# A mixing stage written out in full: gate panels three blocks ahead, the RNN's panel ahead of the attention's, five places for weights

## The chip, the cores and the metric

The kernel runs on one core of a Trainium2 chip. The metric is the device time of one execution in microseconds (us), taken as the median of several runs. The engines are TensorE (PE in the rows; PEld is its weight load), VectorE (DVE), ScalarE (ACT), GpSimd (POOL) and SyncE (SP), which issues most DMAs.

## The reference, cut to what matters

One layer of a hybrid encoder on 1024 prompt tokens and 128 sample tokens, together 1152. The mixer has a forgetting attention with output `o_a` and a gated recurrence (RG-LRU) with output `o_b`. Their outputs are projected, gated and summed:

```python
q, k, v, fl, xb, gb = jnp.split(h @ p['w_in'], SPLITS, axis=-1)
o_a = fox_attention(q, k_all, v_all, logf_all, P)
o_b, new_buf, h_last = rglru_branch(xb, gb, conv_buf, h0, p)
g_a, g_b = jnp.split(jax.nn.sigmoid(h @ p['w_gate'] + p['b_gate']), 2, axis=-1)
mix = g_a * (o_a @ p['w_pa']) + g_b * (o_b @ p['w_pb'])
x = x + g1[:, None, :] * (mix @ p['w_out'])
```

Inside `rglru_branch`, per channel: a convolution of width 4, two block-diagonal products with sigmoids (`r` and `i`), `a = exp(...)`, a square root, a linear scan, and the product with `gelu(gb)`. After the mixer stands a mixture of 32 experts. The line of `mix` is the stage that changes; the end of the recurrence is what stands right ahead of it. Everything is float32.

## The kernel before, in words

The program has three blocks with a barrier between them; the change is in the second. In it every engine has its own list of instructions, executed in the order in which it is written, and semaphores tie the lists together. No scheduler moves anything.

Every large product is done in three passes: a float32 operand is split into a high part (ACT copies it into a rounded type, `wm_hi`, `oa_hi`, `ob_hi`) and a low part (`lo_of`, the difference, on DVE or POOL: `wm_lo`, `oa_lo`, `ob_lo`). `product3` then issues for each of 8 slices of the inner dimension three matmuls (hi x lo, lo x hi, hi x hi), 24 in all. 24 matmuls that give 128 channels of 384 tokens are called a panel here.

**The end of the recurrence.** The 1024 RNN channels go in 8 steps of 128. In `step(new, old)` PE projects the new step's `xb` and `gb` (3 panels each) and makes the `gates` of the old one: products for the three thirds of the tokens, which ACT turns into `r` and `i` (L1201, L1202). ACT follows with Exp (L1207), Tanh (L1211) and Sqrt (L1213), DVE with the chain of `recur`: L1473, L1475, then after the square root L1478, the scan L1489, and L1495, which writes the branch's output `obT`. The last step (number 7) has no new step beside it: `step(None, (CH // 2 - 1, 1))`. Then PE turns the last states (8 small transposes, L1819), ACT copies them out (L1258) and issues four DMAs.

**The mixing stage.** The 1152 tokens go in 3 groups of 384, and in each group the 1024 channels in 8 blocks of 128, so 24 blocks. The changed kernel numbers them x = 0 to 23 through all groups, and so does this text. A block is 4 panels, q = 0 to 3: gate a, gate b (inputs `h_hi`, `h_lo`), attention (`oa_hi`, `oa_lo`), RNN (`ob_hi`, `ob_lo`). Each q has its own place `wm[q]` for weights, 4 KB of high and 4 KB of low part in each partition, the low part over the raw weights. SP loads a place (`panel`, L945, 512 KB) as soon as PE is done with it; ACT splits off the high part (L1251) and DVE the low part (L339). ACT makes the sigmoids of the gates (L1271), DVE multiplies the two projections by them (L1525), POOL adds the two products (L1063) and stores the block to `mix_d`. The blocks run in hardware loops (`Fori`) of two blocks a turn.

At the start of each group SP loads the group's 384 columns of the attention's output from memory (`group`, L949, 1536 KB) into `oa`, once the previous group's last attention panel is done, since `oa` and its low part are one place. ACT (L1289, L1292) and DVE split `oa` and the group's columns of `obT`, in four pieces each.

Of the kernel before, what the change touches and what calls it, by code (L numbers as in the profile page):

```python
# [62 lines left out]
def trunk(nc, a, o):  # L63

    (y_p, y_s, k_p, v_p, lf_p, cv_p, h_p, k_s, v_s, lf_s, cv_s, h_s) = o
    with ExitStack() as ctx:
# [69 lines left out]
        kTs = sb("kTs", [P, CH, SMP])  # L136
# [68 lines left out]
        Fp, onesw = (t[:].rearrange("p c n -> p (c n)")[0:H, :] for t in (qTs, kTs))  # L205
# [45 lines left out]
        wm = [view(WR, 2048 * q, CH, P) for q in range(4)]  # L251
        wmh = [part(f"wm_hi{q}", "weights", 2048 * q + 1024, CH, P) for q in range(4)]
        wml = [part(f"wm_lo{q}", "weights", 2048 * q, CH, P) for q in range(4)]
# [4 lines left out]
        BANK = (0, 2, 1, 3)  # L258
        sg = [[view(mixtmp, 1536 * s + NG * k, NG) for k in range(2)] for s in range(2)]
        tm = [[view(mixtmp, 1536 * s + NG * (2 + k), NG) for k in range(2)] for s in range(2)]  # L260
# [546 lines left out]
        with nc.Block() as block:  # L807
# [3 lines left out]
            def _(e):  # L811
# [131 lines left out]
                def panel(n, m, q):  # L943
                    w, off = ((w_gate, 0), (w_gate, D), (w_pa, 0), (w_pb, 0))[q]
                    e.dma_start(wm[q], w[:, :, bass.ds(m * P + off, P)]).then_inc(sem(f"wm_in{q}"), 16)  # L945
# [4 lines left out]
                for q, s in enumerate(("xb_mm", "gb_mm")):  # L950
                    e.wait_ge(sem(s), CH * 3)
                    panel(0, 0, q)
                for j in range(2):
                    e.wait_ge(sem(f"y_made{j}"), CH // 2)
                    e.wait_ge(sem(f"tails{j}"), CH)
                for q in (2, 3):
                    panel(0, 0, q)
                    if q == 2:
                        group(0)
                for n in range(G3):  # L960
                    if n:
                        for q in range(4):
                            e.wait_ge(sem(f"wm_mm{q}"), n * CH)
                            panel(n, 0, q)
                            if q == 2:
                                group(n)

                    def panels4(m):
                        for q in range(4):
                            e.wait_ge(sem(f"wm_mm{q}"), n * CH + m)  # L970
                            panel(n, m, q)
                    early = ((G1, 2), (A2, 4), (B2, 3)) if n == G3 - 1 else ()
                    if early:
# [3 lines left out]
                    for m, (dst, piece) in enumerate(early, 1):  # L977
                        panels4(m)
                        mod_load(e, dst, piece, "early_in")
                    with e.Fori(1 + len(early), CH) as m:  # L980
                        panels4(m)
# [4 lines left out]
            def _(e):  # L986
# [69 lines left out]
                pads(CH // 2 - 1, 1)  # L1056

# [15 lines left out]
            def _(e):  # L1073
# [140 lines left out]

                def step(new, old, more=True):

                    if new:
# [11 lines left out]
                        if more:  # L1229
                            split_x(0, m + 1)  # L1230
                    if old:
                        gates(*old)
                    if new:
# [4 lines left out]
                        if more:  # L1238
                            split_x(1, m + 1)
                e.wait_ge(sem("bw_zero2"), 2)  # L1240
# [7 lines left out]
                def split_m(q, m):  # L1248

                    e.wait_ge(sem(f"wm_in{q}"), m * 16 + 16)  # L1250
                    act(wmh[q], wm[q], ACT.Copy).then_inc(sem(f"wm_hi{q}"), 1)  # L1251
                split_m(0, 0)
                split_m(1, 0)
# [1288 lines left out]
```

## Time and profile before

| | |
|---|---|
| median of 3 runs | 2313.45 us (2309.19 to 2314.59) |
| the profiled execution | 2317.18 us |
| its span, first to last instruction | 2315.5 us |
| PE busy | 2035.9 us, 88% of the span |
| DVE, ACT, POOL busy | 1292.4, 1080.3, 359.2 us |
| mean granted TensorE clock | 0.941 of full |

The rows further below are from this one execution. A timeline row is: start, duration, engine, line, operation, output<-inputs, count, and in brackets how long the engine had been idle before it and who released it. A row of the view by stretches is: the stretch, its length, then for PE, PEld, DVE, ACT, POOL the busy time and in parentheses the instructions, then the granted clock (1.00 is 2.4 GHz, 0.50 is 1.2 GHz), the share of the DMA engines, and GB/s. A DMA row is: what, who issued it, how many, KB each, us from issue to landing. Line numbers are those of the kernel before.

### The profile page before, as it was taken

The page shows a single profiled execution, that of the slowest core. Times are in us where ns is not written, and L with a number is a line of the kernel's source. Part 1 is how long each engine was busy: PE and PEld are TensorE (multiplying, and loading weights), DVE is VectorE, ACT ScalarE, POOL GpSimd, SP SyncE. Part 2 cuts the span into 40 slices and gives each one's busy share as a digit, 9 for nine tenths or more (in the row PEclk, how much of TensorE's full clock was granted, in tenths as well). Part 3 has the DMA queues.
Part 4 walks back from the last instruction along what each step waited for, and adds up shares of the span by engine and source line. Part 5 has one row for each costly group of instructions (what it writes and reads, how often), then busy time and mean ns, then how long its engine had stood idle before and what let it go on. Part 6 is the DMA issues. An engine that isn't in the chain of part 4 may idle for free. (4 is left out here: it accounts for less than half of the span.)

```text
span 2315.5 us, 30794 instructions
## 1 busy us (share of the span) xinstructions
PE 2035.9 (88%) x11801; PEld 1740.2 (75%) x11801; DVE 1292.4 (56%) x1732; ACT 1080.3 (47%) x1408; POOL 359.2 (16%) x277
## 2 busy tenths in 40 slices
PE   5997999999776899987999999696699999999960
PEld 2886777777534799977999999585588888888850
DVE  3522555555533345554343433434688888888857
ACT  3322344444323355564343332222378787777843
POOL 2000000000001122200101010231022122222214
PEclk9998999999978999998999999897699999999985
DMA  6222111112267411115454674433499999999955
GB/s 247 92 82 71 56 57 57 57 57 93 62 229 251 131 39 39 39 29 155 140 165 132 204 189 122 143 118 136 161 372 387 371 376 381 390 378 381 379 215 200
DMA packets 247444, 415.70 MB, mean 180 GB/s; under 512 B 23687, under 2 KB 187143, under 8 KB 221730
## 3 DMA queue, kind: packets, MB, share of 16 engines
q1 hardware_dynamic: 234402, 383.23, 48.0%
q0 software_dynamic: 11008, 24.20, 2.8%
q10 hardware_dynamic: 1920, 6.70, 0.7%
q8 instruction: 76, 1.25, 0.2%
q14 instruction: 38, 0.31, 0.0%
HBM read 382.65 MB, written 45.66 MB: 185 GB/s over the span
## 5 line engine op out<-in xcount | busy, mean ns | idle before, releaser
L339 DVE TENSOR_TENSOR ew_lo<-region,ew_hi 128x2048 fp32r<-128x2048 f32 x192 | 432.9, 2287 | 34.6 <-ACT ew_hi L2059 33.5
L2059 ACT ACTIVATE ew_hi<-region 128x2048 fp32r<-128x2048 f32 x192 | 368.3, 1919 | 121.6 <-DMA region<-in_w 120.1
L339 DVE TENSOR_TENSOR wm_lo<-weights,wm_hi 128x1024 fp32r<-128x1024 f32 x96 | 117.4, 1225 | 231.9 <-ACT wm_hi L1251 231.9
L2471 PE MATMUL PS<-ew_lo,xT_hi 128*128 128x512 f32 x512 | 203.4, 397 | 10.7 <-issue 10.4
L1251 ACT ACTIVATE wm_hi<-weights 128x1024 fp32r<-128x1024 f32 x96 | 101.7, 1061 | 236.9 <-DMA weights<-in_w_gate 112.1
L2473 PE MATMUL PS<-ew_hi,xT_hi 128*128 128x512 f32 x512 | 200.8, 392 | 0.0
L2472 PE MATMUL PS<-ew_hi,xT_lo 128*128 128x512 f32 x512 | 200.2, 391 | 0.0
L1334 DVE CUSTOM_DVE_ANT_0 region<-PS,region 128x896 f32<-128x896 f32 (+7 forms) x128 | 91.9, 755 | 156.4 <-PE PS L1572 156.4
L1095 ACT ACTIVATE region<-region,small 128x896 f32<-128x896 f32 (+7 forms) x128 | 98.9, 772 | 128.6 <-DVE small L1334 128.6
L346 PE MATMUL PS<-h_lo,wx_hi 128*128 128x384 f32 x384 | 133.6, 348 | 3.1 <-POOL wx_lo L339 3.1
L346 PE MATMUL PS<-h_lo,wm_hi 128*128 128x384 f32 x384 | 129.2, 336 | 1.4 <-issue 1.4
L347 PE MATMUL PS<-h_hi,wx_lo 128*128 128x384 f32 x384 | 129.3, 337 | 0.0
L348 PE MATMUL PS<-h_hi,wx_hi 128*128 128x384 f32 x384 | 129.3, 337 | 0.0
L347 PE MATMUL PS<-h_hi,wm_lo 128*128 128x384 f32 x384 | 129.0, 336 | 0.0
L348 PE MATMUL PS<-h_hi,wm_hi 128*128 128x384 f32 x384 | 128.9, 336 | 0.0
L2471 PEld LDWEIGHTS PS<-ew_lo,xT_hi 128*128 128x128 f32 x512 | 96.9, 189 | 33.0 <-issue 13.5
L2473 PEld LDWEIGHTS PS<-ew_hi,xT_hi 128*128 128x128 f32 x512 | 96.7, 189 | 20.7
L2472 PEld LDWEIGHTS PS<-ew_hi,xT_lo 128*128 128x128 f32 x512 | 96.9, 189 | 19.4
L2497 PE MATMUL PS<-ew_lo,hhT_hi 128*128 128x512 f32 x256 | 103.4, 404 | 6.1 <-DVE ew_lo L339 6.1
L1953 POOL DMA_INDIRECT weights<-h_d,rows x32 | 68.2, 2131 | 252.3 <-PE PS L2464 204.9
L1958 POOL DMA_INDIRECT y_d<-weights,dest x32 | 65.3, 2040 | 266.6 <-ACT weights L2082 266.6
L2499 PE MATMUL PS<-ew_hi,hhT_hi 128*128 128x512 f32 x256 | 100.9, 394 | 0.0
(377 smaller groups left out, 4815.6 us busy)
## 6 DMA issues: line engine op xcount, KB each, us to landing
region<-in_w SPq DMA_DIRECT2D x192, 1024.0 KB, 8.1
weights<-in_w_gate SPq DMA_DIRECT2D x48, 512.0 KB, 4.2
region<-in_w_mod SPq DMA_DIRECT2D x20, 1024.0 KB, 6.6
weights<-in_w_in SPq DMA_DIRECT2D x36, 512.0 KB, 3.9
weights<-in_w_pa SPq DMA_DIRECT2D x24, 512.0 KB, 3.8
weights<-in_w_pb SPq DMA_DIRECT2D x24, 512.0 KB, 3.8
region<-y_d SPq DMA_DIRECT2D x18, 512.0 KB, 6.7
region<-F_d SPq DMA_DIRECT2D x16, 512.0 KB, 5.9
```

Source lines behind the costliest of these rows:

```text
L339: return eng.tensor_tensor(lo, x, hi.bitcast(F32), ALU.subtract)
L346: mm(out, lh(c), rl(c), start=c == 0, stop=False)
L347: mm(out, ll(c), rh(c), start=False, stop=False)
L348: last = mm(out, lh(c), rh(c), start=False, stop=c == CH - 1)
L1095: act(sP[g % 2][hh][:, 0:n], sP[g % 2][hh][:, 0:n], ACT.Exp, scale=-1.0, bias=mn[:, u:u + 1], accum_out=ls[:, u:u + 1]).then_inc(sem(f"exp ...
L1251: act(wmh[q], wm[q], ACT.Copy).then_inc(sem(f"wm_hi{q}"), 1)
L2059: act(ewh[u], ew[u], ACT.Copy).then_inc(sem(f"eu_hi{u}"), 1)
L2471: mm(out, lh(c), ewl[u][:, c, :], start=first and c == 0, stop=False)
L2472: mm(out, ll(c), ewh[u][:, c, :], start=False, stop=False)
L2473: last = mm(out, lh(c), ewh[u][:, c, :], start=False, stop=end and c == 3)
L2497: mm(out, hhTh[:, c, :], ewl[u][:, q, :], start=c == 0, stop=False)
L2499: last = mm(out, hhTh[:, c, :], ewh[u][:, q, :], start=False, stop=c == 3)
```

## The change

The mixing stage is no longer a loop. A list `mix_order` names all 96 panels in PE's order, and each engine's list is written from it. Six gate panels (of blocks 0, 1, 2) come first; then, for each block x: the RNN's panel of x, both gate panels of x + 3, the attention's panel of x. The first six gate panels are put among the last step of the recurrence: on PE one before the last step's first two `gates`, two between these and the third, three behind it. The places for weights are now five (`kTs` with a part of `region4` is number 4): 0, 1 and 4 in turn for the first six panels, later one each for RNN, attention and the two gates. POOL splits the low parts of panels 0, 1, 2, 4, 5, 6, DVE all others. Sigmoids have four places in turn, and the gated products lie in `kTs` and `qTs`.

```diff
+        LEAD = 3
+        XS = G3 * CH
+        mix_order = [("gate", x, q) for x in range(LEAD) for q in range(2)]
+        for x in range(XS):
+            mix_order.append(("ob", x, 1))
+            if x + LEAD < XS:
+                mix_order += [("gate", x + LEAD, 0), ("gate", x + LEAD, 1)]
+            mix_order.append(("oa", x, 0))
+        first_slots = (0, 1, 4, 0, 1, 4)
+        mix_slot = [first_slots[k] if k < 2 * LEAD else {"ob": 0, "oa": 1, "gate": 2 + q}[kind] for k, (kind, x, q) in enumerate(mix_order)]
...
@@ SyncE
+                def panel_in(k):
+                    kind, x, q = mix_order[k]
+                    if mix_turn[k]:
+                        e.wait_ge(sem(f"wm_mm{mix_slot[k]}"), mix_turn[k])
...
                 def group(n):
+                    if n:
+                        e.wait_ge(*panel_used(mix_place["oa", n * CH - 1, 0]))
+                    else:
+                        for j in range(2):
+                            e.wait_ge(sem(f"y_made{j}"), CH // 2)
+                            e.wait_ge(sem(f"tails{j}"), CH)
+                        e.wait_ge(sem("wm_mm4"), 2)
                     e.dma_start(oa, oa_d.rearrange("(c p) t -> p c t", p=P)[:, :, n * NG:(n + 1) * NG]).then_inc(sem("oa_in"), 16)
+                for k in range(2 * LEAD):
+                    panel_in(k)
+                for x in range(XS):
+                    panel_in(mix_place["ob", x, 1])
+                    if x % CH == 0 and x:
+                        group(x // CH)
+                    if x == 0:
+                        panel_in(mix_place["oa", x, 0])
+                    if x + LEAD < XS:
+                        for q in range(2):
+                            panel_in(mix_place["gate", x + LEAD, q])
+                    if x == 0:
+                        group(0)
+                    else:
+                        panel_in(mix_place["oa", x, 0])
...
@@ GpSimd
+                for k in (0, 1, 2, 4, 5, 6):
+                    split_m(k)
@@ ScalarE, in the last step that still has a new one
                         if more:
                             split_x(0, m + 1)
+                        else:
+                            split_m(0)
...
                             split_x(1, m + 1)
+                        else:
+                            split_m(1)
@@ ScalarE, last step of the recurrence and mixing
+                put_gate(0)
+                split_m(2)
+                e.wait_ge(sem("scan"), CH - 1)
+                last_gates(0)
+                last_gates(1)
+                put_gate(1)
+                split_m(3)
+                last_gates(2)
...
+                split_ob(0)
+                split_m(7)
+                for k in range(2 * LEAD, len(mix_order)):
+                    kind, x, q = mix_order[k]
+                    if k + 2 < len(mix_order):
+                        split_m(k + 2)
+                    if kind == "gate":
+                        put_gate(k)
+                    if (kind, q) == ("gate", 0) and x % CH == LEAD:
+                        split_oa(x // CH)
+                    if kind == "oa" and x % CH == CH - 1 and x + 1 < XS:
+                        split_ob(x // CH + 1)
@@ TensorE
-                step(None, (CH // 2 - 1, 1))
+                panel(0)
+                gates(CH // 2 - 1, 1, 0)
+                gates(CH // 2 - 1, 1, 1)
+                panel(1)
+                panel(2)
+                gates(CH // 2 - 1, 1, 2)
+                for k in range(3, 2 * LEAD):
+                    panel(k)
+                e.wait_ge(sem("h_cp"), 2 * CH)
...
+                for k in range(2 * LEAD, len(mix_order)):
+                    panel(k)
```

DVE's list has the same shape as ACT's: `split_m(k + 2)`, then for a projection the product with the sigmoid, then the pieces of `oa` or `ob`.

SP at the change from the first group to the second, before: two gate panels of the new group, an attention panel, then the group's `oa`, then the RNN's panel.

```order
L945 DMA weights<-in_w_gate 128x8x128 x2
L945 DMA weights<-in_w_pa 128x8x128
L949 DMA region<-oa_d 128x8x384
L945 DMA weights<-in_w_pb 128x8x128
L980 UNCONDITIONAL_BRANCH
```

The same place in SP's list of the changed kernel: the load of `oa` stands ahead of the gate panels of block 11.

```order
L978 DMA weights<-in_w_pa 128x8x128
L978 DMA weights<-in_w_pb 128x8x128
L988 DMA region<-oa_d 128x8x384
L978 DMA weights<-in_w_gate 128x8x128 x2
L978 DMA weights<-in_w_pa 128x8x128
```

The load of `oa` has moved from behind the two gate panels to ahead of them.

ACT at the same change of group, before (`wm_hi_65` to `wm_hi_68` are the high parts of places 0 to 3):

```order
L1251 ACTIVATE wm_hi_65<-weights 128x1024
L1271 ISA
L1271 ACTIVATE mixtmp<-PS,pT 128x384
L1251 ACTIVATE wm_hi_66<-weights 128x1024
L1251 ACTIVATE wm_hi_67<-weights 128x1024
L1294 REGISTER_ALU
L1294 COMPARE_AND_BRANCH
L1289 ACTIVATE oa_hi<-region 128x768 x4
L1292 ACTIVATE ob_hi<-region 128x768 x4
```

ACT there in the changed kernel (`wm_hi_66` is now place 0, for the RNN, `wm_hi_67` place 1, for the attention, `wm_hi_68` and `wm_hi_69` the two gates):

```order
L1251 ACTIVATE wm_hi_67<-weights 128x1024
L1295 ACTIVATE mixtmp<-PS,pT 128x384
L1251 ACTIVATE wm_hi_66<-weights 128x1024
L1295 ACTIVATE mixtmp<-PS,pT 128x384
L1251 ACTIVATE wm_hi_68<-weights 128x1024
L1351 ACTIVATE ob_hi<-region 128x768 x4
L1251 ACTIVATE wm_hi_69<-weights 128x1024
L1251 ACTIVATE wm_hi_67<-weights 128x1024
L1295 ACTIVATE mixtmp<-PS,pT 128x384
L1341 ACTIVATE oa_hi<-region 128x768 x4
```

The pieces of `ob` now stand directly behind the split of place 2, which holds gate a of block 11, and the pieces of `oa` three splits later.

DVE there in the changed kernel (`wm_lo_74` and `wm_lo_72` are the low parts of gate b and of the attention's panel; `kTs` and `qTs` take the gated products):

```order
L1591 TENSOR_TENSOR qTs<-PS,mixtmp 128x384
L362 TENSOR_TENSOR ob_lo<-region,ob_hi 128x2x384 x4
L362 TENSOR_TENSOR wm_lo_74<-weights,wm_hi_69 128x1024
L1591 TENSOR_TENSOR kTs<-PS,mixtmp 128x384
L362 TENSOR_TENSOR wm_lo_72<-weights,wm_hi_67 128x1024
L362 TENSOR_TENSOR oa_lo<-region,oa_hi 128x768 x4
```

DVE's pieces of `ob` stand behind the product of block 7, and that behind the low part of block 11's gate a; in the kernel before the pieces of `oa` and `ob` stood together.

ACT at the end of the recurrence, in the changed kernel, from the Exp of the last step on (`wm_hi_67` belongs to panel 4, `wm_hi_70` to panel 5, L1295 makes a sigmoid of a gate):

```order
L1316 ACTIVATE weights<-weights,sp 128x1152
L1318 ACTIVATE weights<-weights,small 128x1152
L1251 ACTIVATE wm_hi_67<-weights 128x1024
L1321 ACT_TABLE_LOAD
L1321 ACTIVATE weights<-weights 128x1152
L1251 ACTIVATE wm_hi_70<-kTs 128x1024
L1295 ACT_TABLE_LOAD
L1295 ACTIVATE mixtmp<-PS,pT 128x384 x2
L1251 ACTIVATE wm_hi_66<-weights 128x1024
```

In the kernel before Exp, Tanh and Sqrt stood here alone, with the state copy L1258 right behind them.

## Rows read from the trace of the kernel before

**Rows 1.** Stretches in the mixing stage: within a group, and across a change of group.
```profile
1100.00:1120.00 20.00, 20.00 (x117) 20.00 (x117) 7.49 (x8) 7.03 (x8) 2.70 (x4) 1.00 0.49 141
...
1180.00:1200.00 20.00, 19.35 (x112) 19.03 (x111) 13.97 (x17) 11.90 (x15) 1.57 (x2) 1.00 0.70 214
```
**Rows 2.** Timeline of PE, from the last projection to block 1.
```profile
1017.14 2.74 PE L1750 MATMUL PS<-region,weights 128*128 128x384 f32 x8
...
1024.92 2.93 PE L1750 MATMUL PS<-region,weights 128*128 128x384 f32 x4 [5.04 <-ACT weights L1202]
...
1029.21 0.66 PE L346 MATMUL PS<-h_lo,wm_hi 128*128 128x384 f32 x1 [1.36 <-issue]
...
1040.20 1.05 PE L1819 MATMUL PS<-ident,hc 128*36 128x128 f32 x8 [0.64 <-DVE hc L1492]
...
1053.70 0.66 PE L346 MATMUL PS<-oa_lo,wm_hi 128*128 128x384 f32 x1 [12.45 <-DVE oa_lo L339]
...
1074.01 0.33 PE L346 MATMUL PS<-oa_lo,wm_hi 128*128 128x384 f32 x1
...
1078.17 0.33 PE L346 MATMUL PS<-ob_lo,wm_hi 128*128 128x384 f32 x1
```
**Rows 3.** Waits of PE from 1060 to 1470 us: total, times, longest.
```profile
PE PS L346 <- DVE wm_lo L339: 3.2, 3, 1.8
```
**Rows 4.** Stretches right after PE's two long pauses.
```profile
1029.20:1033.00 3.80, 3.79 (x12) 3.80 (x13) 1.34 (x1) 3.68 (x4) 0.00 (x0) 0.50 0.00 0
...
1053.70:1057.30 3.60, 3.60 (x12) 3.60 (x13) 3.60 (x5) 3.60 (x6) 0.00 (x0) 0.55 0.43 109
```
**Rows 5.** Timeline of ACT over the last two steps of the recurrence.
```profile
1002.32 1.28 ACT L1201 ACT_TABLE_LOAD   x1 [0.78 <-PE PS L1750]
...
1009.08 0.58 ACT L1201 ACTIVATE weights<-PS,pT 128x384 f32<-128x384 f32 x1 [3.46 <-PE PS L1750]
...
1017.91 1.25 ACT L1237 ACTIVATE region<-PS 128x384 f32<-128x384 f32 x3
1019.04 1.07 ACT L1251 ACTIVATE wm_hi<-weights 128x1024 fp32r<-128x1024 f32 x1
...
1030.37 1.26 ACT L1207 ACTIVATE weights<-weights,sp 128x1152 f32<-128x1152 f32 x1
...
1032.99 1.28 ACT L1213 ACT_TABLE_LOAD   x1
1034.29 1.17 ACT L1213 ACTIVATE weights<-weights 128x1152 f32<-128x1152 f32 x1
1041.35 1.02 ACT L1258 ACTIVATE qTs<-PS 36x1024 f32<-36x1024 f32 x1 [5.89 <-PE PS L1819]
```
**Rows 6.** Timeline of DVE: pieces of the first group, and a panel's low part and product.
```profile
1052.60 3.56 DVE L339 TENSOR_TENSOR oa_lo<-region,oa_hi 128x768 fp32r<-128x768 f32 x4 [4.85 <-ACT oa_hi L1289]
...
1183.19 1.23 DVE L339 TENSOR_TENSOR wm_lo<-weights,wm_hi 128x1024 fp32r<-128x1024 f32 x1 [2.27 <-ACT wm_hi L1251]
1184.33 0.55 DVE L1525 TENSOR_TENSOR mixtmp<-PS,mixtmp 128x384 f32<-128x384 f32 x1
```
**Rows 7.** The same kind of low part on POOL (tile wx_lo): min, median, max in ns.
```profile
L339 POOL TENSOR_TENSOR wx_lo<-weights,wx_hi x16: 2337/2526/3462, 779.5 to 993.5; 128x1024 fp32r<-128x1024 f32 x16
```
**Rows 8.** Timeline of SP at the change from group 0 to group 1.
```profile
1178.20 0.37 SPq L945 DMA_DIRECT2D weights<-in_w_pa  x1
1178.61 0.58 SPq L949 DMA_DIRECT2D region<-oa_d  x1
1182.36 0.37 SPq L945 DMA_DIRECT2D weights<-in_w_pb  x1
```
**Rows 9.** DMA issues: those at 1178.6 and 1182.4, and a gate panel at 1044.0.
```profile
region<-oa_d SPq DMA_DIRECT2D x1, 1536.0 KB, 7.7
...
weights<-in_w_pb SPq DMA_DIRECT2D x1, 512.0 KB, 5.6
...
weights<-in_w_gate SPq DMA_DIRECT2D x1, 512.0 KB, 11.2
```
**Rows 10.** DMA issues of the whole execution: panels of the gates.
```profile
weights<-in_w_gate SPq DMA_DIRECT2D x48, 512.0 KB, 4.2
```

More of the change, by code:

```diff
@@ L249, in trunk @@
         sp8 = sb("sp8", [P, CH])
-        wm = [view(WR, 2048 * q, CH, P) for q in range(4)]
-        wmh = [part(f"wm_hi{q}", "weights", 2048 * q + 1024, CH, P) for q in range(4)]
-        wml = [part(f"wm_lo{q}", "weights", 2048 * q, CH, P) for q in range(4)]
+        kT_lo = nc.alloc_sbuf_tensor_at("kT_lo", [P, D], F32R, offset=at["kTs"])[:, :].rearrange("p (c n) -> p c n", c=CH)
+        wm = [view(WR, 2048 * s, CH, P) for s in range(4)] + [kTs]
+        wmh = [part(f"wm_hi{s}", "weights", 2048 * s + 1024, CH, P) for s in range(4)] + [part("wm_hi4", "region4", 8 * D, CH, P)]
+        wml = [part(f"wm_lo{s}", "weights", 2048 * s, CH, P) for s in range(4)] + [kT_lo]
         oa = view(R4, 0, CH, NG)
@@ L975, in _ @@
                         e.dma_start(wo[0], w_out[:, :, 0:512]).then_inc(sem("early_in"), 16)
                         e.wait_ge(sem("mod_st"), 16 * 8)
[L977 to L981, printed above, removed]
+                    if x in early:
+                        mod_load(e, *early[x], "early_in")
@@ L1213, in gates, with split_m @@
                     act(rr, rr, ACT.Sqrt).then_inc(sem("root"), 1)
+                def split_m(k):
+                    e.wait_ge(sem(f"wm_in{mix_slot[k]}"), mix_turn[k] * 16 + 16)
+                    act(wmh[mix_slot[k]], wm[mix_slot[k]], ACT.Copy).then_inc(sem(f"wm_hi{mix_slot[k]}"), 1)
                 def step(new, old, more=True):
@@ L1263, in _, with split_oa @@
                 e.dma_start(cv_s[0].rearrange("b k d -> (b k) d"), hrow[12:36, :]).then_inc(sem("hc_out"), 16)
[L1264 to L1285 removed]
+                def split_oa(n):
                     e.wait_ge(sem("oa_in"), n * 16 + 16)
@@ L1547, in _ @@
                         lo_of(nc.vector, obl[:, c:c + 2, cols], obT[:, c:c + 2, cols], obh[:, c:c + 2, :]).then_inc(sem("ob_lo"), 1)
-                    last = n == G3 - 1
-                    with e.Fori(0, CH // 2 - last) as i:
-                        for j in range(2):
-                            chunk(n, i, j)
-                chunk(G3 - 1, CH // 2 - 1, 0)
-                chunk(G3 - 1, CH // 2 - 1, 1, False)
+                split_m(3)
+                recur(CH // 2 - 1, 1)
+                split_ob(0)
+                split_m(7)
+                for k in range(2 * LEAD, len(mix_order)):
+                    kind, x, q = mix_order[k]
+                    if k + 2 < len(mix_order):
+                        split_m(k + 2)
+                    if kind != "gate":
+                        gated(k)
+                    if (kind, q) == ("gate", 0) and x % CH == LEAD:
+                        split_oa(x // CH)
+                    if kind == "oa" and x % CH == CH - 1 and x + 1 < XS:
+                        split_ob(x // CH + 1)
             @block.tensor
@@ L1822, in _ @@
[L1822 to L1831 removed]
+                    xh, xl = {"gate": (hTh[:, :, cols], hTl[:, :, cols]), "oa": (oah, oal), "ob": (obh, obl[:, :, cols])}[kind]
@@ L1832, in trunk @@
+                e.wait_ge(sem("h_cp"), 2 * CH)
+                for jj in range(2):
+                    e.wait_ge(sem(f"tails{jj}"), CH)
+                for c in range(CH):
+                    last = tr(PS[0:36, 6 + c // 4, (c % 4) * P:(c % 4 + 1) * P], hc[:, c, :], ident[:])
+                last.then_inc(sem("hc_ps"), 1)
+                for k in range(2 * LEAD, len(mix_order)):
+                    panel(k)
         clear_semaphores()
```

213 lines of the change are left out of this document (96 added, 117 removed).

## The prediction

> **What bounds the kernel now.** I read the view by stretches first, then PE's timeline where the stretches show holes, then ACT, DVE and SP there, and last the times to landing. Within a group of the mixing stage PE is busy for all of 20 us and ACT and DVE for about 7 each [rows 1]: PE is the bound, the others only have to be in time. A panel takes 1078.17 - 1074.01 = 4.16 us [rows 2]; 96 panels make 399.4 us, and the change takes none away. So it can only win or lose in PE's pauses. There are two kinds.
> - The end of the recurrence: PE pauses 5.04, 1.36, 0.64 and 12.45 us [rows 2] and then 1.8 us more [rows 3], and after both long pauses it runs at 1.2 GHz for 3.6 to 3.8 us [rows 4].
> - The two changes of group: of the 3.2 us in three waits the longest, 1.8, lies at the start, so 1.4 us are left for both [rows 3]. That is little, though the load of `oa` is issued at 1178.61 and lands 7.7 us later [rows 8, 9]: the two gate panels of the new group, 8.3 us, lie over it.
>
> **The end of the recurrence, part by part.** I walk it in the clock of the profiled execution. What is compared is the start of the eighth panel, 1078.17 before [rows 2]: behind it both kernels have 89 panels, counting this one, to go.
> - The first split, of panel 0's weights, now stands ahead of ACT's gates of step 6. Its load leaves when the projection of `xb` ends, about 1001.0, takes 4.2 us [rows 10] and the split 1.07 [rows 5], so ACT goes on at 1006.3 in place of 1002.32 [rows 5]. The gates' first pair (table load 1.28 and two sigmoids of about 0.5) is ready at 1008.7. PE needed it at about 1007.5, since ACT's third pair, released by PE's next gates, starts at 1009.08 [rows 5]. Everything up to the Gelu comes 1.2 us later: a loss of 1.2, contained in the walk.
> - Gelu then ends at 1020.4 (17.91 + 1.25 + 1.2), and panel 0 runs from there to 1024.6 where PE paused 5.04 us. The gates' four products take 2.74 us [rows 2], to 1027.4. Panel 1's weights are issued at 1018.5, land at 1022.7, are split by ACT to 1023.8 and by POOL in 2.5 us [rows 7], to 1026.3: in time. Panels 1 and 2 follow to 1035.7, the third gates (half of 2.74) to 1037.1, panel 3 to 1041.3.
> - ACT makes the last sigmoids to 1038.3, then a table load and Exp, 2.54, and Tanh, 1.3, to 1042.1; only then the split of panel 4, to 1043.2, and POOL's part, to 1045.7 or, at POOL's longest of 3.46, 1046.7 [rows 5, 7]. PE has waited since 1041.3. I take 1046.2, a new pause of 4.9 us. The square root (1.28 + 1.17, [rows 5]) and panel 5's split end by 1046.7, POOL by 1050: in time. Panels 4 and 5 end at 1054.5, or 1056.1 with a stretch at 1.2 GHz. Such a stretch held 12 matmuls in 3.6 us [rows 4], where 4.16 / 24 = 0.173 each would be 2.1: it costs 1.6 us. I count it, since the 5.04 us pause brought it too.
> - The 8 transposes (1.05, [rows 2]) end at 1057.1. The state copy takes 1.02 [rows 5], four DMA issues on ACT some 1.3, an estimate from the 0.3 to 0.6 of SP's [rows 8]; then come the first piece of `ob` on ACT (about 0.8, by 3.56 / 4 on DVE), DVE's 0.89, and 0.2 of handing over [rows 6]. PE starts the RNN's panel of block 0 at 1061.5: a second new pause, 4.4 us. With 1.6 us of slow clock it ends at 1067.3. The attention's load is no longer on this path: it leaves at 1056 and is wanted only 8.3 us after 1067.
>
> So the eighth panel starts at 1067.3, a gain of 10.9 us. Without any slow stretch it is 14; with both slow for twice as long, and POOL always at its longest, about 7. Behind this point the panels run as before: a load is issued when its place is free, one panel later it has landed (4.2 us), and two are left for 1.07 and 1.23 us of splitting [rows 5, 6, 10].
>
> **The changes of group.** This is the part that decides. `group(n)` waits for the attention's panel of the group's end, block 7 (15), as it must, since `oa` lies in the place that this panel reads. But in SP's list it now stands ahead of the gate panels of block 11 (19), so these are not asked for before that panel ends, at T, although their places are free 8.3 us and 4.2 us earlier. In ACT's list the split of that gate panel (`split_m(k + 2)`) stands directly ahead of the pieces of `ob` for the new group (`split_ob`), and PE's next panel, the RNN's of block 8 (16), needs the first of these pieces. So PE waits, and with it everything, for: the load of `oa`, then the load of a gate panel that it does not need yet, then two splits. Nothing covers it: the gates that were done three blocks ahead are behind PE, and the next gate panels are the ones being waited for.
> - Landing. Before, an attention panel and `oa`, 2 MB together, were issued at 1178.20 and 1178.61 with nothing in flight, and `oa` landed at 1186.3, 8.1 us after the first [rows 8, 9]. The panel issued at 1182.36, behind `oa`, landed at 1188.0, after it [rows 8, 9]. Now it is `oa` and a gate panel, 2 MB again: the gate panel lands at T + 8.1. Bounds: if it overtook `oa`, it would take 4.2 us [rows 10] after 0.6 of issue, T + 4.8; the worst row is a gate panel that landed 11.2 us after its issue, third behind `oa` [rows 9], T + 11.8. I take 8.1, by the row with the same bytes.
> - Then ACT's split, 1.07; DVE's low part and the product of block 7, 1.23 and 0.55 less 0.1 of overlap (ACT's first piece of `ob` is ready in this time); DVE's first piece, 0.89, and 0.2 of handing over: 3.9 us [rows 5, 6]. PE pauses 12.0 us.
> - After it comes a stretch at 1.2 GHz, as after 12.45 us [rows 2, 4]: 1.6 us.
>
> 13.6 us twice is 27.2. The pieces of `oa` come from ACT while PE is at gate b of block 11 and are in time.
>
> The Trainium skill, "DMA: Bandwidth & Descriptors", section "Queues, rings and completion order", says that each DMA engine consumes descriptors in ring order, but that "completion is **not FIFO per issuing engine**". The first half is what [rows 8, 9] show, a panel landing 1.7 us after the `oa` ahead of it. By the second half, a gate panel that overtakes, the sum would be the third case below; no row here shows one.
>
> **The sum.** -10.9 (start) - 1.4 (the old waits go into the new ones) + 27.2 = +14.9 us. The stage's tail is the same: product, POOL's add, store, barrier. Against the profiled execution, 2317.18 (span 2315.5 and 1.7 around it), that gives 2332.1. This execution was 3.7 above the median of the runs, so for a median I say 2313.45 + 14.9 = 2328.4 us.
>
> **The rivals.** 0.3%, 7 us, is about what a measurement of this kernel can tell from no change.
> 1. The forecast: the load of `oa` ahead of gate panels costs 13.6 us twice. Chance 0.76. Its own range is +5 to +24: the landing between T + 6 and T + 10, the slow stretches absent or doubled.
> 2. The change does what it says: the three blocks of gates ahead cover both group changes, and the start's gain stays. For it: after the last gates PE would have work if the pieces of `ob` stood ahead of the split. Against it: the lists of SP and ACT in the order shown. It would give -10.9 - 1.4 = -12.3, 2301.2 us; chance 0.06.
> 3. The gate panel overtakes `oa`. Pause 4.8 + 3.9 = 8.7, with 1.6 of slow clock 10.3, twice 20.6: +8.3, 2321.8 us. Chance 0.10; with it goes a start that gains 14, which can bring it inside 7 us.
> 4. Steady starvation: every panel waits a little, because loads are asked for in a fixed order and near the end 2 MB of `w_out` and three modulation loads stand among them. Only if a panel needs more than about 8 us from its issue does PE feel it. For it: the 11.2 us row [rows 9]. Against it: 4.2 is the median [rows 10]. If ten of them were 3 us late: +30 on top, 2358 us. Chance 0.04.
> 5. No net difference, the gain at the start 14 and the landing at T + 6 without slow stretches (pause 9.9 twice, 19.8): +4.4, 2317.9 us. Chance 0.04.
>
> Faster by over 0.3%: case 2, 0.06. Within 0.3%: case 5, half of case 3 and a little of case 1, 0.12. Slower by over 0.3%: 0.82. The range from 2317 to 2339 holds cases 1, 3 and 5 nearly whole, and leaves out 2 and 4 and the ends of 1.
>
> **What the new profile would show.** PE's timeline should have two pauses of about 12 us, some 130 us apart, each in front of the first matmul with `ob_lo` of blocks 8 and 16 and released by DVE's `ob_lo`; in front of it ACT idle until a DMA from `in_w_gate`, not from `oa_d`, and that DMA landing about 8 us after the attention's panel ended. The granted clock falls to 1.2 GHz there. At the start there should be two pauses of 4 to 5 us, one released by POOL's low part of panel 4, one by `ob_lo` of block 0, in place of the 5 and 12 us. The forecast is wrong in its main step if the pauses at blocks 8 and 16 are under 5 us, in its price if they are far from 12, and wrong at the start if the eighth panel begins before 1064 or after 1071 on the old clock.

## The result, and the profile after

| | before | changed |
|---|---|---|
| median | 2313.64 us (4 runs, 2309.19 to 2314.59) | 2344.32 us (4 runs, 2340.58 to 2349.03) |
| ratio | 1 | 1.0137, interval 1.0115 to 1.016 |
| the profiled execution, its span | 2317.18, 2315.5 us | 2340.58, 2338.9 us |

The changed kernel is 1.4% slower. The forecast said slower, but 2328.4 and at most 2339: the time lies outside its range. The page of the changed kernel says that the work is the same as before; PE's busy time is nearly the same (2036.4 us, 2035.9 before), and what grew is the time in which it does nothing.

```profile
span 2338.9 us, 30329 instructions
...
PE 2036.4 (87%) x11801; PEld 1742.6 (75%) x11801; DVE 1308.5 (56%) x1726; ACT 1070.9 (46%) x1401; POOL 373.2 (16%) x283
```

PE's waits from 980 to 1500 us (released by whom and where: us in total, times, longest):

```profile
PE PS L369 <- DVE ob_lo L362: 29.5, 3, 12.5
PE PS L369 <- POOL mt_lo L362: 17.2, 1, 17.2
PE PS L369 <- DVE wm_lo L362: 6.8, 3, 2.4
PE PS L369 <- POOL wm_lo L362: 4.5, 1, 4.5
PE PS L369 <- ACT region L1277: 2.0, 1, 2.0
```

The first row is the forecast's two pauses and the new one behind the recurrence. The second lies behind the stage, and its 17.2 us were 16.9 before. The third, 6.8 us in three, is one that the forecast did not have. PE's timeline says where each lies:

```profile
1019.93 0.41 PE L369 MATMUL PS<-h_lo,wm_hi 128*128 128x384 f32 x1 [2.00 <-ACT region L1277]
...
1045.32 0.44 PE L369 MATMUL PS<-h_lo,wm_hi 128*128 128x384 f32 x1 [4.54 <-POOL wm_lo L362]
...
1060.95 0.66 PE L369 MATMUL PS<-ob_lo,wm_hi 128*128 128x384 f32 x1 [4.52 <-DVE ob_lo L362]
...
1067.70 0.33 PE L369 MATMUL PS<-h_lo,wm_hi 128*128 128x384 f32 x1
...
1209.26 0.66 PE L369 MATMUL PS<-ob_lo,wm_hi 128*128 128x384 f32 x1 [12.43 <-DVE ob_lo L362]
...
1215.30 0.33 PE L369 MATMUL PS<-h_lo,wm_hi 128*128 128x384 f32 x1
...
1356.93 0.66 PE L369 MATMUL PS<-ob_lo,wm_hi 128*128 128x384 f32 x1 [12.51 <-DVE ob_lo L362]
...
1448.31 0.44 PE L369 MATMUL PS<-oa_lo,wm_hi 128*128 128x384 f32 x1 [2.37 <-DVE wm_lo L362]
...
1454.15 0.33 PE L369 MATMUL PS<-ob_lo,wm_hi 128*128 128x384 f32 x1
...
1460.74 0.44 PE L369 MATMUL PS<-oa_lo,wm_hi 128*128 128x384 f32 x1 [2.27 <-DVE wm_lo L362]
...
1465.03 0.44 PE L369 MATMUL PS<-ob_lo,wm_hi 128*128 128x384 f32 x1
...
1471.66 0.44 PE L369 MATMUL PS<-oa_lo,wm_hi 128*128 128x384 f32 x1 [2.19 <-DVE wm_lo L362]
...
1477.36 0.34 PE L371 MATMUL PS<-oa_hi,wm_hi 128*128 128x384 f32 x1
```

At the start, the 5.04 and 12.45 us of [rows 2] have become 2.00, 4.54 and 4.52, and the eighth panel starts at 1067.70 instead of 1078.17. At 1209 and 1357 stand the two long pauses. From 1448 on every attention panel waits, three times. The last matmul starts at 1477.36; before, it started here:

```profile
1450.27 0.34 PE L348 MATMUL PS<-ob_hi,wm_hi 128*128 128x384 f32 x1
```

**A change of group.** SP's, ACT's and DVE's timelines between the end of the first group's last attention panel and the next RNN panel:

```profile
1196.86 0.37 SPq L988 DMA_DIRECT2D region<-oa_d  x1
1197.27 2.77 SPq L978 DMA_DIRECT2D weights<-in_w_gate  x2
```
```profile
1205.47 1.06 ACT L1251 ACTIVATE wm_hi<-weights 128x1024 fp32r<-128x1024 f32 x1 [12.19 <-DMA weights<-in_w_gate]
1206.43 3.03 ACT L1351 ACTIVATE ob_hi<-region 128x768 fp32r<-128x768 f32 x4
```
```profile
1206.56 1.23 DVE L362 TENSOR_TENSOR wm_lo<-weights,wm_hi 128x1024 fp32r<-128x1024 f32 x1 [15.23 <-ACT wm_hi L1251]
1207.70 0.55 DVE L1591 TENSOR_TENSOR qTs<-PS,mixtmp 128x384 f32<-128x384 f32 x1
1208.17 4.36 DVE L362 TENSOR_TENSOR ob_lo<-region,ob_hi 128x768 fp32r<-128x768 f32 x4
```

Read from the left, this is the forecast's chain: `oa` is issued at 1196.86, the gates behind it, ACT is idle for 12.19 us until a gate's weights arrive (8.6 after the issue of `oa`; the forecast had 8.1), then split, low part, product, and the first piece of `ob`, for which PE has waited. By stretches (columns as in [rows 1]) PE is busy for half of the 20 us, and after the pause its granted clock is that of 1.2 GHz:

```profile
1200.00:1220.00 20.00, 10.74 (x52) 10.77 (x53) 8.80 (x9) 6.23 (x8) 2.20 (x2) 0.67 0.59 171
...
1209.30:1213.20 3.90, 3.90 (x12) 3.90 (x13) 3.90 (x4) 2.05 (x3) 1.24 (x2) 0.51 0.14 55
```

**The end of the stage.** SP's timeline for the attention's panel of block 21 and the RNN's of block 22, and ACT's split of the first (blocks 22 and 23 repeat it):

```profile
1441.81 0.37 SPq L978 DMA_DIRECT2D weights<-in_w_pa  x1
1445.97 0.37 SPq L978 DMA_DIRECT2D weights<-in_w_pb  x1
```
```profile
1445.94 1.06 ACT L1251 ACTIVATE wm_hi<-weights 128x1024 fp32r<-128x1024 f32 x1 [7.71 <-DMA weights<-in_w_pa]
```

Block 20 is the last with gates beside it (those of block 23). Behind them PE alternates RNN and attention, each with one place of its own, so one panel (4.16 us) lies between the end of a panel and the start of the next in the same place. The load alone takes 4.1 (issued at 1441.81, ACT starts on it at 1445.94), the splits 1.06 and 1.23, the handing over some 0.2: 6.6. PE waits the difference, 2.4 (measured: 2.37). The gates' two places lie empty meanwhile.

**Where the time is.** I call stage what lies between the last projection matmul's start (1017.0 before, 1017.6 after) and the start of the stage's last matmul: 433.3 us before, 459.8 after, +26.5. The rest of the span is 1882.2 and 1879.1 us.

| between which points | before | after | difference |
|---|---|---|---|
| last projection to the eighth panel | 61.2 | 50.1 | -11.1 |
| eighth panel to the last matmul | 372.1 | 409.7 | +37.6 |

The +37.6 is made of 12.43 + 12.51 (group changes), 6.83 (three pauses at the end), and time at 1.2 GHz: the RNN's panels behind the two long pauses take 6.04 us (1209.26 to 1215.30) and 5.64 (1356.93 to 1362.57) where 4.16 is usual, +3.4 for both, and at the end 5.84 and 4.29 for 4.16, and 5.70 for 3.99 from first to last matmul, +3.5. Less the old waits, 1.4: 37.3.

### The profile page after: what moved, and what is told of

Read it like the earlier page. It is cut to its first block and busy times, and to the rows that moved or that the text cites. A ratio compares the mean times of both kernels' runs of the same rounds, so it can differ in the third digit from the quotient of the medians.

```text
span 2338.9 us, 30329 instructions
## 1 busy us (share of the span) xinstructions
PE 2036.4 (87%) x11801; PEld 1742.6 (75%) x11801; DVE 1308.5 (56%) x1726; ACT 1070.9 (46%) x1401; POOL 373.2 (16%) x283
## 5 line engine op out<-in xcount | busy, mean ns | idle before, releaser
L362 DVE TENSOR_TENSOR wm_lo<-weights,wm_hi 128x1024 fp32r<-128x1024 f32 x90 | 123.2, 1373 | 184.9 <-ACT wm_hi L1251 183.6
L370 PE MATMUL PS<-h_hi,wm_lo 128*128 128x384 f32 x368 | 123.6, 336 | 0.0
```

The costliest lines, as they stand in the source:

```text
L362: return eng.tensor_tensor(lo, x, hi.bitcast(F32), ALU.subtract)
L370: mm(out, ll(c), rh(c), start=False, stop=False)
```

## The experiments

Kernels are compared by median with the kernel before on the same chip, in two lots (2312.94 us, 23 runs, for the first four; 2311.94, 11 runs, for the next three), and by the stage as defined above, since two executions of one program can differ by several us in the rest.

The stage too holds something that no edit made. PE's first pause, 2.00 us ahead of panel 0, stands in all nine profiles of the changed order, and up to there all nine have the same lists. In four of them PE then ran at full speed, in five at 1.2 GHz for a while, which cost 1.5 to 1.6 us more up to the pause ahead of panel 4. So the stage is given here in two parts; part 2 is what an edit behind the start is read from.

| kernel | granted clock in the 3.8 us from panel 0 on | part 1: last projection to the RNN's first panel | part 2: from there to the last matmul |
|---|---|---|---|
| changed | 1.00 | 43.4 | 416.4 |
| SP's order | 0.67 | 45.9 | 392.0 |
| ACT's and DVE's order | 1.00 | 44.2 | 403.4 |
| places at the end | 0.69 | 45.9 | 409.7 |
| all three | 1.00 | 43.3 | 385.2 |
| both repaired | 0.64 | 45.8 | 376.9 |
| split of panel 4 moved | 1.00 | 39.7 | 377.1 |
| transposes and copy moved too | 0.60 | 39.0 | 377.5 |
| `oa` in halves | 0.68 | 45.7 | 413.4 |

### SP's order alone

```diff
-                    if x % CH == 0 and x:
-                        group(x // CH)
                     ...
                         for q in range(2):
                             panel_in(mix_place["gate", x + LEAD, q])
-                    if x == 0:
-                        group(0)
-                    else:
+                    if x % CH == 0:
+                        group(x // CH)
+                    if x:
                         panel_in(mix_place["oa", x, 0])
```

> One edit to the changed kernel, in SP's list alone: at a change of group the load of oa stands behind the two gate panels of block 11 (19). Theory A (the pause of 12.4 us at blocks 8 and 16 is the wait for a gate panel queued behind oa): the gate panel is there before the attention's panel of block 7 ends, and what is left is DVE's order, product of block 7 and then the first piece of ob, 0.55 + 1.1 and hand over: pauses of 1.6 to 2 us, no stretch at 1.2 GHz; 2 x (12.4 + 1.9 - 1.8) = 25 us less than the changed kernel. Theory B (the pause is the group's own work, oa and its splits, wherever the gate panels stand): the pauses stay above 8 us. Theory C (it moves: oa, now asked for later behind the gates, is late for the attention's panel of block 8): pauses of 1.8 us at ob and some 3 to 5 us more at the first oa panel of the group, 15 to 19 us less. The end of the stage keeps its three pauses of 2.2 to 2.4 us.

Measured: 2316.61 us (11 runs), ratio to before 1.0015 [1.0004, 1.0026]; the stage 437.8, 22.0 less than the changed kernel's, of which part 2 gives 24.4 (25 expected). PE's timeline at both group changes:

```profile
1204.68 0.41 PE L369 MATMUL PS<-ob_lo,wm_hi 128*128 128x384 f32 x1 [1.68 <-DVE ob_lo L362]
1206.26 0.44 PE L369 MATMUL PS<-ob_lo,wm_hi 128*128 128x384 f32 x1 [0.30 <-DVE ob_lo L362]
...
1340.30 0.41 PE L369 MATMUL PS<-ob_lo,wm_hi 128*128 128x384 f32 x1 [1.68 <-DVE ob_lo L362]
```

12.4 us have become 2.0, twice. The place of one load in SP's list is most of the loss. What is left of each pause is DVE's product of the old group's last block, which cannot start before PE's panel ends, and the first piece of `ob`, which stands behind it in DVE's list. The three pauses at the end stay (1.92, 2.30, 1.83): they have another cause.

### ACT's and DVE's order alone

The same edit in both lists:

```diff
+                    if kind == "oa" and x % CH == CH - 1 and x + 1 < XS:
+                        split_ob(x // CH + 1)
                     if k + 2 < len(mix_order):
                         split_m(k + 2)
                     ...
-                    if kind == "oa" and x % CH == CH - 1 and x + 1 < XS:
-                        split_ob(x // CH + 1)
```

> One edit to the changed kernel, in ACT's and DVE's lists alone: at the last block of a group the pieces of ob stand ahead of the split of panel k + 2; SP's order stays. Theory A: PE goes through the RNN's panel of block 8 (16) without a pause, and then waits for the gate panel that lands 8.1 us after T (the end of the group's last attention panel), plus 1.06 of ACT and 1.23 of DVE: T + 10.6, less 4.2 of the RNN's panel, a pause of about 6.3 us in front of the first h_lo of block 11 (19), released by wm_lo; 2 x 6.1 plus part of the slow stretch, 12 to 14 us less than the changed kernel. Theory B (the pause is the group's own work): no change, pause at the same place.

Measured: 2325.94 us (5 runs), 1.0064 [1.0046, 1.0082], the stage 447.6 (-12.2; part 2: -13.0). The pause has moved one panel on and got shorter; it stands in front of the gate panel now, and the low part of its weights ends it (7.16 us at the second change of group):

```profile
1205.85 0.69 PE L369 MATMUL PS<-h_lo,wm_hi 128*128 128x384 f32 x1 [6.99 <-DVE wm_lo L362]
```

So the pause of 12.4 needed both orders: the gate's weights come late, and the pieces of `ob` stand behind them. With the pieces ahead PE does the RNN's panel (4.16 us) inside the wait and is spared the product and the first piece at its end (some 1.2); these are the 5.4, and 7.0 remain. SP's order alone leaves 2.0, so it is the larger part.

### The places at the end alone

```diff
+        for what, slot in ((("ob", XS - 2, 1), 2), (("oa", XS - 2, 0), 3)):
+            mix_slot[mix_order.index(what)] = slot
```

Block 22 takes the gates' two places, which are free by then.

> One edit to the changed kernel: the two panels of block 22 use the places 2 and 3, which are free since the last gate panel, so that in blocks 21 to 23 RNN and attention no longer take turns in two places. Theory A (the three pauses of 2.2 to 2.4 us are load 4.1 + split 1.06 + low part 1.23 + hand over = 6.6 against 4.16 of the one panel between): all three pauses go, 6.8 us, and the slow stretches behind them, about 3.6 (five panels take 5.84 or 4.3 in place of 4.16): 10 us less. Theory B (the pauses come from DVE's or ACT's order at the end): they stay. The pauses of 12.4 us stay in both.

Measured: 2335.42 us (5 runs), 1.0104 [1.0085, 1.0122], the stage 455.6: -4.2, where -10 was expected. Part 1, which the edit does not touch, was 2.5 longer in this profile, with the slow stretch at panel 0; part 2 is 6.7 less. Two of the three pauses are gone, and one is left:

```profile
1454.63 0.44 PE L371 MATMUL PS<-oa_lo,wm_hi 128*128 128x384 f32 x1 [2.26 <-DVE wm_lo L364]
```

It is the attention of block 21. It still takes the place of block 20's, and between the two stands only the RNN of 21; the edit begins one block too late. The cause holds, since the panels that got a place free for longer do not wait.

### All three

> The three edits together (SP's order, the pieces of ob ahead of the split, places 2 and 3 for block 22). Theory A: no pause above 0.5 us from the first RNN panel to the end of the stage: 2 x (12.4 + 1.9) + 6.8 + 3.6 = 39 us less than the changed kernel, that is about 2304 us, 9 to 12 us under the kernel before, which is the gain at the end of the recurrence (10.5) and at the old changes of group (1.4). Theory D (some 3.6 us of the 30.7 between the medians lie outside this stage and belong to the change): it ends 5 to 8 us under the kernel before only.

Measured: 2310.28 us (12 runs), 0.9991 [0.998, 1.0003]: the changed order is now as fast as the kernel before. The stage is 428.5, 4.8 less than before, where 9 to 12 less were expected. Part 1 is that of the changed kernel. In part 2 two pauses account for the gap, one of them new:

```profile
1351.31 0.44 PE L371 MATMUL PS<-ob_lo,wm_hi 128*128 128x384 f32 x1 [2.00 <-DVE wm_lo L364]
...
1426.27 0.45 PE L371 MATMUL PS<-oa_lo,wm_hi 128*128 128x384 f32 x1 [2.39 <-DVE wm_lo L364]
```

The second is that of the experiment above. The first is block 17's RNN panel. Its DMA row says why (KB each, us to landing), 2 MB of the next stage's weights being ahead of it in SP's queue:

```profile
region<-in_w_out SPq DMA_DIRECT2D x1, 2048.0 KB, 13.4
...
weights<-in_w_pb SPq DMA_DIRECT2D x1, 512.0 KB, 12.0
```

### Both repaired

```diff
-        for what, slot in ((("ob", XS - 2, 1), 2), (("oa", XS - 2, 0), 3)):
+        for what, slot in ((("oa", XS - 3, 0), 2), (("ob", XS - 2, 1), 3), (("oa", XS - 2, 0), 0), (("ob", XS - 1, 1), 1), (("oa", XS - 1, 0), 2)):
...
-                        e.dma_start(wo[0], w_out[:, :, 0:512]).then_inc(sem("early_in"), 16)
+                    if x == 2 * CH + 4:
+                        e.dma_start(wo[0], w_out[:, :, 0:512]).then_inc(sem("early_in"), 16)
```

> The kernel of the three edits with two repairs of what its trace still shows: in the last three blocks the panels take places so that at least two panels lie between a place's release and its next use (attention 21 in place 2, RNN 22 in 3, attention 22 in 0, RNN 23 in 1, attention 23 in 2), and the 2 MB of w_out are asked for at block 20 in place of 16. Theory A (the pauses of 2.4 us at block 21 and of 2.0 us at the RNN's panel of block 17, whose load stood behind w_out for 12.0 us, and a stretch at 1.2 GHz behind each): both go, 4.4 + 3.2 = 7.6 us less than the three edits alone; from the end of the last projection to the last matmul of the stage 421 us (428.5 with the three edits, 433.3 in the kernel before), median about 2303 us. Theory B (the slack of the loads is what matters and the shift of w_out starves blocks 20 to 23): pauses of 2 to 5 us appear there, no gain.

Measured: 2300.99 us (5 runs), 0.9954 [0.9937, 0.997]. The stage is 422.8 us, with a slow stretch at panel 0 that the last kernel's profile did not have; part 2 is 8.3 less (7.6 expected). The two repairs were made together; the places act at blocks 21 to 23 and the 2 MB at block 17, so each pause that is gone has its own. Behind the first RNN panel PE's timeline has no pause over 1 us any more. What is left lies at the end of the recurrence.

### The start: ACT's split of panel 4 moved

```diff
                 split_m(3)
+                split_m(4)
                 last_gates(2)
...
-                split_m(4)
+                split_m(5)
...
-                split_m(5)
```

> The same, and in ACT's list the split of panel 4 stands ahead of the last sigmoids of the recurrence (where ACT waits for PE anyway), that of panel 5 between Tanh and Sqrt. Theory A (the pause of 4.5 us in front of panel 4 is ACT's Exp and Tanh ahead of the split, then POOL): that pause goes. But Exp, the scan and so the RNN's output are hardly earlier, so the pause in front of the first RNN panel grows by what the other gives up, unless the state copy ends earlier too: panels 4 and 5 end 4.5 + 1.6 us earlier, transposes then wait for the scan (about 1050.3 on the old clock in place of 1055.4), and the first RNN panel starts 4 to 5 us earlier. Stage 416 to 417 us. Theory B (the first RNN panel is bound by the chain of Exp, Sqrt, scan and y alone): the pauses swap, stage unchanged at 421.

Measured: 2297.94 us (6 runs), 0.9937 [0.9919, 0.9954], the stage 416.8, 6.0 less. The 4.54 us before panel 4 have become 0.4. Some of the 6.0 is not the edit's: the kernel just before had the slow stretch at panel 0 and this one has not. Against the kernel of all three edits, which also ran at full speed there and has the same lists up to the RNN's first panel as the one just before, part 1 is 3.6 less. Two waits follow panel 5: the transposes now wait for the recurrence itself, and the RNN's panel for `ob` as before.

```profile
1052.48 1.05 PE L1892 MATMUL PS<-ident,hc 128*36 128x128 f32 x8 [1.93 <-DVE hc L1558]
...
1058.05 0.66 PE L371 MATMUL PS<-ob_lo,wm_hi 128*128 128x384 f32 x1 [4.51 <-DVE ob_lo L364]
```

### The start: transposes and state copy behind the first RNN panel too

```diff
-                e.wait_ge(sem("oas_st"), 16)
-                e.wait_ge(sem("hc_ps"), 1)
-                act(hrow, banks(6, 2, 36), ACT.Copy).then_inc(sem("hrow"), 1)
-                ... (the four DMA issues)
+                def states_out(): ...
...
+                    if k == 2 * LEAD + 1:
+                        states_out()
@@ TensorE
+                panel(2 * LEAD)
...
-                for k in range(2 * LEAD, len(mix_order)):
+                for k in range(2 * LEAD + 1, len(mix_order)):
```

> The same as the last, and the transposes of the states, the state copy and its four DMA issues stand behind the first RNN panel instead of ahead of it. Theory A (ACT's 1.0 us copy, 1.3 us of issues and PE's 1.05 us of transposes lie on the path to the first piece of ob): the first RNN panel starts 2 to 3 us earlier than with the last edit, as soon as DVE has written the RNN's output (about 1051.6) plus 2 us of pieces; stage 413 to 415 us, median some 8 us under that of the kernel before at least. Theory B (bound by the recurrence's chain): no further gain over the last.

Measured: 2296.18 us (6 runs), 0.9934 [0.9918, 0.995]; the stage 416.5, no less than the 416.8 above. PE's timeline has one pause in place of the two, and PE goes on 0.7 us earlier than above (1058.05 there; the first gate panel starts at 1020.68 there and 1020.74 here), which the 8 transposes, 1.05 us, now take later:

```profile
1057.37 0.66 PE L371 MATMUL PS<-ob_lo,wm_hi 128*128 128x384 f32 x1 [5.19 <-DVE ob_lo L364]
```

That reads like "the recurrence's chain alone binds", but the two profiles do not have the same start: this one has the slow stretch at panel 0 (granted clock 0.60) and the other has not. ACT's and DVE's timelines tell the two causes apart. DVE's last operation of the recurrence, which writes the RNN's output, and ACT's first pieces of `ob`, with the split of panel 4 moved:

```profile
1052.34 1.34 DVE L1561 TENSOR_TENSOR region<-region 128x1152 f32<-128x1152 f32 x1
```
```profile
1056.07 3.05 ACT L1352 ACTIVATE ob_hi<-region 128x768 fp32r<-128x768 f32 x4 [1.42 <-issue]
```

And with the transposes and the copy moved too:

```profile
1055.39 3.05 ACT L1354 ACTIVATE ob_hi<-region 128x768 fp32r<-128x768 f32 x4 [2.59 <-DVE region L1565]
```

In the first the output is there at 1053.68, and ACT, still at the state copy and the four DMA issues, takes it up at 1056.07, 2.4 us later. In the second it is there at 1055.31 and ACT takes it up 0.1 us later. From the output to PE's first RNN matmul 4.4 us have become 2.1. But the output itself came 1.6 us later, counted from the last projection (36.9 for 35.3), behind the slow stretch. So the edit removed what its theory A named, worth 2.3 us at PE, of which the later transposes take back 1.05, and the slow stretch, which no edit made, hid it in this pair of profiles. With this edit in place the recurrence's own chain is what binds, and the second theory holds for what is left.

From there to the end the stage is filled; stretches at a change of group and at the end:

```profile
1200.00:1220.00 20.00, 20.00 (x118) 20.00 (x117) 10.59 (x11) 10.01 (x13) 2.63 (x2) 1.00 0.63 178
...
1415.00:1435.00 20.00, 20.00 (x117) 19.91 (x115) 5.89 (x8) 3.19 (x3) 4.07 (x4) 1.00 0.33 99
```

This version is faster than both: 0.66% under the kernel before. It keeps the change's three ideas, and differs from it in the order of SP's, ACT's and DVE's lists and in which place a panel takes.

### The changed kernel with `oa` loaded in halves

Only half of `oa` (768 KB) stays ahead of the gates' loads, the other half comes behind them.

```diff
-                        group(x // CH)
+                        group(x // CH, 0)
                     ...
+                    if x and x % CH == 0:
+                        group(x // CH, 1)
```

> The changed kernel with one edit: the load of oa is cut in two, and at a change of group the first 768 KB stand where all 1536 KB stood, the rest behind the two gate panels. Theory A (the gate panel lands when what is queued ahead of it has gone through, 1.5 MB in some 4.2 us): 0.75 MB less ahead of it is 2.1 us less, both pauses 10.3 us in place of 12.4 and 12.5. Theory B (a fixed cost: latency of the load, or the splits): they stay at 12.4. Theory C (the descriptors of oa and of the gate panel run mixed on the 16 DMA engines): the gate panel gains less than 1 us.

Measured (one run, 2338.02 us): pauses of 10.63 and 10.39 us in place of 12.43 and 12.51. The stage is 459.1, only 0.7 less: part 1 was 2.3 longer in this profile, with the slow stretch at panel 0, and part 2 is 3.0 less. SP's timeline and ACT's split:

```profile
1194.91 0.37 SPq L992 DMA_DIRECT2D region<-oa_d  x1
1195.33 1.13 SPq L978 DMA_DIRECT2D weights<-in_w_gate  x2
1196.50 3.28 SPq L992 DMA_DIRECT2D region<-oa_d  x1
```
```profile
1201.73 1.06 ACT L1257 ACTIVATE wm_hi<-weights 128x1024 fp32r<-128x1024 f32 x1 [10.39 <-DMA weights<-in_w_gate]
```

The gate's weights come 6.8 us after the first issue instead of 8.6. The pause follows the bytes ahead in the queue, 1.8 to 2.1 us for 768 KB. If the gate's load overtook `oa`, as the third case of the forecast had it, halving `oa` would have changed nothing. The Trainium skill, "DMA: Bandwidth & Descriptors", section "Queues, rings and completion order", says that completion is not first in, first out per issuing engine; in the changed kernel the gate's load at the group change came behind the `oa` ahead of it, by 1.8 us (6.8 for `oa` and 8.6 for the gate from the same point), and no load examined here overtook another.

## Why the prediction was wrong, and what of it was right

1. **The end of the recurrence: right.** Eighth panel at 1067.3 forecast, 1067.70 measured (1067.1 if the two profiles are laid on each other at the last projection). New pauses 4.9 and 4.4 forecast, 4.54 and 4.52 measured, each with the releaser named. Part of the agreement to 0.4 us is luck: the RNN's first panel started 0.5 us earlier than forecast and took 6.75 us (1060.95 to 1067.70), 1.0 more than forecast, more of it being at 1.2 GHz. The causes are the ones that the walk took. For the first, ACT's split behind Tanh, with POOL's part behind it: with the split moved the pause is 0.4. For the second, transposes, state copy and DMA issues ahead of the pieces of `ob`: in the changed kernel ACT starts on the RNN's output 3.9 us after it is there (1053.70 + 1.35 = 1055.05, then 1058.96; DVE's and ACT's rows are below), where with these moved it starts after 0.1 us.

```profile
1053.70 1.35 DVE L1560 TENSOR_TENSOR region<-region 128x1152 f32<-128x1152 f32 x1
```
```profile
1058.96 3.05 ACT L1351 ACTIVATE ob_hi<-region 128x768 fp32r<-128x768 f32 x4 [1.42 <-issue]
```

2. **The changes of group: right in place and cause, a little cheap.** 12.0 and 1.6 us twice were forecast, 12.43 and 12.51 and 1.9 and 1.5 measured: +1.1 in all. The gate landed after 8.6 and not 8.1; the remaining chain was 3.8 (1205.47 to 1209.26) where 3.9 was forecast. The cause is shown by taking it away, in SP's list (-24.4 in part 2) and in ACT's and DVE's (-13.0).
3. **"Behind this point the panels run as before: ... and two are left for 1.07 and 1.23 us of splitting": this step failed.** It holds for blocks 1 to 20, where the gate panels of the block three ahead stand between RNN and attention. In the last three blocks there are no gates left, and two places in turn leave one panel, 4.16 us, for 6.6 us of load and splits. The missing term is three pauses, 6.83, and 3.5 at 1.2 GHz behind them: +10.3. A block counted ahead has to run out at the end, and the walk of 96 panels was only made for the first eight and the group changes. Shown by giving the panels other places: with block 22 moved two of the three pauses go, with blocks 21 to 23 moved all do.
4. **The fourth rival (steady starvation)** had the mechanism of step 3, a place asked for too late, but put it in all blocks and at ten places; it was in three, at the end. Its other part, the 2 MB of `w_out` among the loads, cost no pause in the changed kernel, and 2.0 us with SP's, ACT's and DVE's lists in the other order.
5. **The sum.** -10.9 - 1.4 + 27.2 = +14.9 was forecast for the stage. With step 2's +1.1 and step 3's +10.3 it is +26.3; the profiles show +26.5. The medians show +30.7, with an interval from +26.6 to +37.0. The other 4 are open. The profiled execution of the changed kernel is the fastest of its four (2340.58; the others 2344.14 to 2349.03) and the one with the highest granted clock (0.939; the others 0.934 to 0.937), and it had no slow stretch at panel 0; so part of the 4 may be slow stretches in the other three, which have no profile. An estimate from the other side: the medians of the five edited kernels up to "both repaired", each with what its part 2 saved put back, lie 26 to 29 us above the kernel before. The rest of the span was between 1875.0 and 1885.8 us in the ten profiles, with no order by kernel (1882.2 before, 1879.1 after, in the opposite direction). That the change costs something in the experts' stage is neither shown nor excluded.
6. **The range** was made from the terms that I had; the widest of them was the landing of one load, which came out within 0.5 us. It would have had to allow for a stretch that was not walked.

## What to carry to other kernels

With a ring of places, count for every panel how many others run between the end of its place's last user and its own start, to the very last one: a schedule that works ahead by some blocks runs dry at the end, and there places of another kind lie idle that the last panels can take. When a load is moved in a queue, read the next load behind it and who is queued behind that load's consumer; here one line in SP's list and one in ACT's and DVE's each made part of the same 12 us pause, and each had to be moved before the time was back. An order that loses can still be the better one: with its lists and places put right this one went from 1.4% slower to 0.7% faster. And before a small edit is judged by one profile each, compare a stretch that the edit does not touch; here it differed by 1.6 us at the start, which was most of what one edit gained.

## What the runs showed of the hardware

A pause of PE costs more than its length only sometimes. In the changed kernel 1.2 GHz followed the pauses of 2.37 and 2.19 us (granted clock 0.55 and 0.63 in the 3.8 us behind them) and not that of 2.27 between them. The pause of 2.00 us at the first panel was followed by full speed here, but not in the kernel with SP's order alone, where the same pause at the same place was followed by a granted clock of 0.67; of the nine profiles of the changed order five show it (0.60 to 0.69) and four do not (1.00). The stretches after each (changed kernel, then the other):

```profile
1448.30:1452.10 3.80, 3.79 (x13) 3.79 (x14) 1.31 (x2) 1.06 (x1) 1.55 (x2) 0.55 0.35 116
1460.70:1464.50 3.80, 3.76 (x21) 3.77 (x22) 1.20 (x2) 1.06 (x1) 1.56 (x2) 1.00 0.38 125
1019.90:1023.70 3.80, 3.77 (x22) 3.80 (x23) 3.23 (x4) 1.60 (x2) 0.48 (x1) 1.00 0.84 252
```
```profile
1023.50:1027.30 3.80, 3.76 (x15) 3.79 (x16) 3.24 (x4) 1.75 (x2) 0.63 (x1) 0.67 0.82 246
```

What decides it was not tried. Such a stretch cost 1.5 to 1.9 us in most places and 2.6 in the RNN's first panel (6.75 us for 4.16). And DVE's four pieces of `ob` took 4.36 us at the group change where four pieces of the same size took 3.56 in [rows 6]; POOL was adding a block in that time, and whether that is the cause was not tried either.
